# Moving the expert weights' conversion copies, the first modulation matmuls and the attention helper units in a two-layer diffusion block

**Profile.** The page is one execution under the profiler, slowest core; times in us unless marked ns, Lnnn a source line. Parts: engine busy times, 40 slices in busy tenths (PEclk is TensorE's granted clock), DMA queues, the critical chain, the costliest instruction groups (busy, mean ns, idle before and its releaser), DMA issues.

```text
span 3946.8 us, 59616 instructions; the slowest of 8 cores (3892.9 to 3946.8 us)
## 1 busy us (share of the span) xinstructions
PE 3351.2 (85%) x20843; PEld 1920.0 (49%) x20843; DVE 1639.9 (42%) x3102; ACT 1437.4 (36%) x2214; POOL 455.5 (12%) x466
## 2 busy tenths in 40 slices
PE   4787888882699999768888886379999999999998
PEld 2343333331245554223333333257777777777776
DVE  1444777762244445443777754212222222222222
ACT  2544687871421111543588854011111111111111
POOL 0000101101001000000101013221111111111111
PEclk9898999996799999889999987689999999999999
DMA  7233699999939451701599999721664445344211
GB/s 156 62 49 71 73 109 97 101 109 150 187 58 132 82 88 35 96 11 47 59 109 110 111 123 189 211 68 23 203 209 151 146 148 188 108 129 171 55 28 22
DMA packets 218481, 421.95 MB, mean 107 GB/s; under 512 B 32240, under 2 KB 152432, under 8 KB 210928
## 3 DMA queue, kind: packets, MB, share of 16 engines
q0 software_dynamic: 187584, 347.16, 52.7%
q1 hardware_dynamic: 30608, 70.98, 6.2%
HBM read 833.89 MB, written 192.73 MB: 260 GB/s over the span
## 4 chain that ended last, share of the span: by engine, by line
PE 67%; DVE 9%; ACT 8%; issue 6%; another core or an unknown queue 5%; DMA 3%; POOL 0%; DVEq 0%; ACTq 0%; SPq 0%; POOLq 0%
PE psall L244 67%; ACT pt L271 2%; DVE rec L309 2%; DMA out<-xrow 2%; DMA xin<-x 1%; ACT L271 1%; DVE t L298 1%; DVE tmp L298 1%; DVE oe L305 1%; DVE xT L298 1%; ACT sq L271 1%; ACT sqq L271 1%; ACT hb L271 1%; DVE kf L305 1%
## 5 line engine op out<-in xcount | busy, mean ns | idle before, releaser
L244 PE MATMUL psall<-hTt,wb 128*128 128x256 bf16 x8096 | 912.4, 273 | 84.9 <-DMA wb<-wsc,wix 39.0
L244 PEld LDWEIGHTS psall<-hTt,wb 128*128 128x128 bf16 x8096 | 792.8, 98 | 207.9 <-issue 89.8
L275 DVE TENSOR_TENSOR aT<-sg,psall 128x256 bf16<-128x256 f32 x506 | 213.2, 421 | 1096.7 <-PE psall L244 988.8
L271 ACT ACTIVATE pt<-psall,rk 128x1024 bf16<-128x1024 f32 (+1 forms) x592 | 619.5, 1092 | 124.5 <-PE psall L244 122.6
L271 ACT ACTIVATE sg<-psall 128x256 f32<-128x256 f32 (+1 forms) x524 | 204.7, 391 | 1067.4 <-PE psall L244 993.4
L244 PE MATMUL psall<-wb,aT 128*128 128x512 bf16 x2024 | 459.2, 379 | 0.0
L244 PE MATMUL psall<-hT,wr 128*128 128x512 bf16 (+1 forms) x1760 | 353.5, 361 | 97.0 <-DMA wr<-ffn_w_down 91.6
L244 PE MATMUL psall<-pt,va 128*128 128x512 bf16 x1168 | 363.1, 389 | 51.2 <-DVE oe L305 50.6
L244 PE MATMUL psall<-qf,kf 96*128 96x512 bf16 x1168 | 358.1, 387 | 16.4 <-ACT pt L271 11.9
L244 PEld LDWEIGHTS psall<-hT,wr 128*128 128x128 bf16 x1760 | 172.5, 98 | 269.1 <-issue 105.3
L244 PEld LDWEIGHTS psall<-wb,aT 128*128 128x128 bf16 x2024 | 198.0, 98 | 209.6
(11 more groups left out here) (237 smaller groups left out, 3037.9 us busy)
## 6 DMA issues: line engine op xcount, KB each, us to landing
wsc<-moe_w_gate POOLq DMA_DIRECT2D x40, 1024.0 KB, 71.3
wsc<-moe_w_up POOLq DMA_DIRECT2D x40, 1024.0 KB, 80.2
wsc<-moe_w_down POOLq DMA_DIRECT2D x40, 1024.0 KB, 90.0
wb<-wsc SPq DMA_DIRECT2D x5, 3072.0 KB, 33.7
adab<-ada_w POOLq DMA_DIRECT2D x24, 512.0 KB, 6.9
adab<-ada_w POOLq DMA_DIRECT2D x8, 1536.0 KB, 12.5
hs<-zt SPq DMA_DIRECT2D x23, 520.0 KB, 27.6
hld<-hs SPq DMA_DIRECT2D x23, 520.0 KB
```

Of the source, the lines that this page charges most:

```text
L244: return s.op("pe", lambda: nc.tensor.matmul(out.ap, lhsT=lhsT.ap, rhs=rhs.ap, start=start, stop=stop), reads=[lhsT, rhs], writes=[out])
L271: return s.op("act", lambda: nc.scalar.activation(out=out.ap, in_=in_.ap, func=func, **kw), reads=rd, writes=wr)
L275: return s.op(eng, lambda: e.tensor_tensor(out=out.ap, in0=a.ap, in1=b.ap, op=op), reads=[a, b], writes=[out])
```

**Starting point.**

| | us |
|---|---|
| median of 3 runs | 3950.11 |
| range of the runs | 3942.51 to 4266.55 |
| profiled execution, its own time | 3947.81 |
| its span, slowest core | 3946.8 |
| TensorE matmul busy | 3351.2 (85%) |
| VectorE busy | 1639.9 (42%) |
| ScalarE busy | 1437.4 (36%) |

**Reference program.**

```python
def _attend(q, k, v):
    # bidirectional softmax attention, swept over 128-query blocks
    # q (B, S, H, Dqk), k (B, T, H, Dqk), v (B, T, H, Dv) -> (B, S, H * Dv)
    b, s, h, d = q.shape
    nb = s // Q_BLOCK
    scale = d ** -0.5
    qb = jnp.moveaxis(q.reshape(b, nb, Q_BLOCK, h, d), 1, 0)

    def block(qblk):
        sc = jnp.einsum('bqhd,bkhd->bhqk', qblk, k).astype(jnp.float32) * scale
        p = jax.nn.softmax(sc, axis=-1).astype(v.dtype)
        return jnp.einsum('bhqk,bkhd->bqhd', p, v)

    o = lax.map(block, qb)  # (nb, B, Q_BLOCK, H, Dv)
    return jnp.moveaxis(o, 0, 1).reshape(b, s, h * v.shape[-1])

def _swiglu(h, wg, wu, wd):
    return (jax.nn.silu(h @ wg) * (h @ wu)) @ wd

def _moe_swiglu(h, router_w, wg, wu, wd):
    # top-2-of-8 routed SwiGLU experts; softmax over the two selected logits
    b, s, d = h.shape
    t = h.reshape(b * s, d)
    logits = (t @ router_w).astype(jnp.float32)
    top_v, top_i = lax.top_k(logits, TOP_K)
    w = jax.nn.softmax(top_v, axis=-1)
    gates = jnp.einsum('nk,nke->ne', w, jax.nn.one_hot(top_i, N_EXPERTS, dtype=jnp.float32)).astype(h.dtype)
    out = jnp.zeros_like(t)
    for e in range(N_EXPERTS):
        out = out + gates[:, e:e + 1] * _swiglu(t, wg[e], wu[e], wd[e])
    return out.reshape(b, s, d)

def reference(x, c, ctx, c_ctx, ada_w, ada_b, mix_norm_g, ffn_norm_g, w_in, q_lat_g, kv_lat_g, w_uq, w_ukv,
              q_norm_g, k_norm_g, conv_w, conv_b, conv_ln_g, conv_ln_b, w_out, ffn_w_gate, ffn_w_up, ffn_w_down,
              router_w, moe_w_gate, moe_w_up, moe_w_down):
    rows = x.shape[1] // GRID_W
    rope = _axial_rope(rows)  # latent tokens only; context tokens carry no position
    for l in range(DEPTH):
        last = l == DEPTH - 1
        sx = _modulation(c, ada_w[l], ada_b[l])                 # six (B, 1, D)
        sc = _modulation(c_ctx[None, :], ada_w[l], ada_b[l])    # six (1, 1, D)

        # context side: reads only context tokens
        hc = _adaln(ctx, mix_norm_g[l], sc[0], sc[1])
        if last:
            kv_cols = hc @ w_in[l][:, OFF_CKV:OFF_CONV]
            k_c, v_c = _mla_keys_values(kv_cols[..., :KV_LORA], kv_cols[..., KV_LORA:],
                                        w_ukv[l], kv_lat_g[l], k_norm_g[l], None)
        else:
            cols_c = hc @ w_in[l]
            k_c, v_c = _mla_keys_values(cols_c[..., OFF_CKV:OFF_KR], cols_c[..., OFF_KR:OFF_CONV],
                                        w_ukv[l], kv_lat_g[l], k_norm_g[l], None)
            mix_c = _mixer_out(cols_c, k_c, v_c, None, w_uq[l], q_lat_g[l], q_norm_g[l],
                               conv_w[l], conv_b[l], conv_ln_g[l], conv_ln_b[l], w_out[l])
            ctx_next = ctx + sc[2] * mix_c
            ctx_next = ctx_next + sc[5] * _channel_mixer(
                _adaln(ctx_next, ffn_norm_g[l], sc[3], sc[4]), l,
                ffn_w_gate, ffn_w_up, ffn_w_down, router_w, moe_w_gate, moe_w_up, moe_w_down)

        # latent side: reads all latent tokens plus all context tokens
        hx = _adaln(x, mix_norm_g[l], sx[0], sx[1])
        cols_x = hx @ w_in[l]                                   # (B, S, IN_COLS)
        k_x, v_x = _mla_keys_values(cols_x[..., OFF_CKV:OFF_KR], cols_x[..., OFF_KR:OFF_CONV],
                                    w_ukv[l], kv_lat_g[l], k_norm_g[l], rope)
        k_all = jnp.concatenate([k_x, k_c], axis=1)             # (B, S + CTX_LEN, H, QK_HEAD)
        v_all = jnp.concatenate([v_x, v_c], axis=1)
        mix_x = _mixer_out(cols_x, k_all, v_all, rope, w_uq[l], q_lat_g[l], q_norm_g[l],
                           conv_w[l], conv_b[l], conv_ln_g[l], conv_ln_b[l], w_out[l])
        x = x + sx[2] * mix_x
        x = x + sx[5] * _channel_mixer(
            _adaln(x, ffn_norm_g[l], sx[3], sx[4]), l,
            ffn_w_gate, ffn_w_up, ffn_w_down, router_w, moe_w_gate, moe_w_up, moe_w_down)

        if not last:
            ctx = ctx_next
    return x

```

**Patch.**

- Casts: 13 instead of 18 in layer 0's attention and 14 in layer 1's; the others move to both layers' projections (three and four), layer 1's convolution (two), both Fourier stages (one each), and layer 0's channel mixer (eight instead of six). None is left behind attention in layer 1.
- Attention: in a step that ends a query block, the next head's preparation unit is issued behind the value matmuls and the copies of the sums, and no normalising operation is taken from the list in that step.
- Start: the modulation matmuls of each 128 rows of `ada_w` are issued behind the transposes of one x tile, instead of all behind the last; x's transposes leave PSUM bank 0 to them. The `rope` and `d256` loads come behind the x loads on channels of their own.
- Late x halves are copied out of PSUM by VectorE alone, instead of by VectorE and ScalarE in turn, and their loads have channels of their own.

```diff
--- before.py
+++ after.py
@@ -455,8 +455,6 @@
     P.dma("sp", vecs[:, :], vecs_d, cconst)
     P.dma("sp", identf[:, :], identf_d, cconst)
     P.dma("sp", cb[:, :], cb_d, cconst)
-    P.dma("sp", rope[:, :], rope_d, cconst)
-    P.dma("sp", d256[:, :, :], d256_d.rearrange("(i p) c -> p i c", p=128), cconst)
     identb = lambda a=128, b=128: cb[0:a, 0:b]
     ones = lambda a=128, b=128: cb[0:a, 128:128 + b]
     permv = cb[0:96, 256:352]
@@ -928,18 +926,21 @@
             xin = [P.alloc("xin", [128, D], F32) for _ in range(4)]
             cx = [P.chan("xin%d" % i_) for i_ in range(4)]
             tiles = [(x_d, i, xT, i * 128) for i in range(16)] + [(ctx_d, i, cT, i * 128) for i in range(2)]
-            def x_half(n, half, bk, xt, xo):
+            def x_half(n, half, bk, xt, xo, ev=("dve", "act")):
                 (src, i, dst, t0) = tiles[n]
                 for q in range(4):
                     P.transpose(ps[:, bk, q * 128:(q + 1) * 128], xt[:, xo + q * 128:xo + (q + 1) * 128], identf[:, :])
                 src_v = ps[:, bk, :].w(lambda a: a.rearrange("p (q t) -> p q t", q=4))
-                P.copy(dst[:, half * 4:half * 4 + 4, t0:t0 + 128], src_v, eng=("act" if half else "dve"))
+                P.copy(dst[:, half * 4:half * 4 + 4, t0:t0 + 128], src_v, eng=ev[half])
 
             for n in range(8):
                 P.dma("sp", xin[n % 4][:, :], x_d[n * 128:(n + 1) * 128, :], cx[n % 4])
                 for half in range(2):
-                    x_half(n, half, (2 * n + half) % 8, xin[n % 4], half * 512)
+                    x_half(n, half, 1 + (2 * n + half) % 7, xin[n % 4], half * 512)
+                ada_mm(0, n, adab[n], 0, 0, 16)
             P.release(*xin)
+            P.dma("sp", rope[:, :], rope_d, P.chan("rope"))
+            P.dma("sp", d256[:, :, :], d256_d.rearrange("(i p) c -> p i c", p=128), P.chan("d256"))
             late = [(n, half) for n in range(8, 18) for half in range(2)]
             xlq = []
 
@@ -947,16 +948,14 @@
                 if len(xlq) < len(late):
                     m_ = len(xlq)
                     n, half = late[m_]
-                    P.dma("sp", xh[m_ % 4][:, :], tiles[n][0][tiles[n][1] * 128:(tiles[n][1] + 1) * 128, half * 512:(half + 1) * 512], cx[m_ % 4])
+                    P.dma("sp", xh[m_ % 4][:, :], tiles[n][0][tiles[n][1] * 128:(tiles[n][1] + 1) * 128, half * 512:(half + 1) * 512], P.chan("xh%d" % (m_ % 4)))
                     xlq.append(m_)
 
             def xl_half(m_):
                 n, half = late[m_]
-                x_half(n, half, nb(), xh[m_ % 4], 0)
+                x_half(n, half, nb(), xh[m_ % 4], 0, ("dve", "dve"))
                 xl_load()
 
-            for k in range(8):
-                ada_mm(0, k, adab[k], 0, 0, 16)
             ada_fin(0, 0, 0, 16)
             P.release(*adab)
             xh = [P.alloc("xh", [128, 512], F32) for _ in range(4)]
@@ -1071,7 +1070,7 @@
         for f in mk_adaln(0):
             f()
         for si in range(len(streams)):
-            if l == 1 and 1 <= si <= 3:
+            if l == 1 and si <= 3:
                 cast()
             nxt = mk_adaln(si + 1) if si + 1 < len(streams) else []
             if l == 0 and si + 2 < len(streams):
@@ -1091,6 +1090,8 @@
                 f()
                 if ui == 6:
                     ada_rest()
+                    if l == 0 and 1 <= si <= 3:
+                        cast()
                 want = min(len(nxt), len(nxt) * (ui + 1) // (len(un) - 2))
                 while done < want:
                     nxt[done]()
@@ -1155,6 +1156,8 @@
             if k >= 1:
                 conv_b(cjobs[k - 1][1], cjobs[k - 1][2], cjobs[k - 1][3], k - 1)
             ada_rest()
+            if l == 1 and k in (0, 2):
+                cast()
         P.release(dg, ypx, ypc)
         while adk0[0] < 16 and l == 0:
             ada_rest()
@@ -1379,8 +1383,9 @@
         pend = {}
         small = []
         perh = len(its) // NH
-        cstep = (len(its) - 36) // 18
-        cat = set(range(3, 3 + 18 * cstep, cstep))
+        ncast = 14 if last else 13
+        cstep = (len(its) - 40) // ncast
+        cat = set(range(3, 3 + ncast * cstep, cstep))
         for t in range(len(its) + LA):
             if t in cat:
                 cast()
@@ -1404,12 +1409,19 @@
                     P.act(pt[t % 3][:, :].w(lambda a: a.rearrange("p (b c) -> p b c", b=2)), ps[:, bs:bs + 2, :], AF.Exp, scale=rk[hp][:, j:j + 1])
                 else:
                     P.act(pt[t % 3][:, 0:nq], ps[:, bs, 0:nq], AF.Exp, scale=rk[hp][:, j:j + 1])
-                if (h + 1) in pend:
-                    if t + 3 < len(its) and its[t + 3][0] == h + 1:
-                        pend.pop(h + 1).flush()
+                hn = h + 1
+            u = t - LA
+            ends = u >= 0 and its[u][4] == its[u][6] - 1
+
+            def prep_tick():
+                if t < len(its) and hn in pend:
+                    if t + 3 < len(its) and its[t + 3][0] == hn:
+                        pend.pop(hn).flush()
                     else:
-                        pend[h + 1].tick()
-            u = t - LA
+                        pend[hn].tick()
+
+            if not ends:
+                prep_tick()
             if u >= 0:
                 h, qi, q0, nq, ki, j, nk = its[u]
                 hp = h % 2
@@ -1432,7 +1444,9 @@
                                 small.append(lambda o_=o_, rc=rc, no=no, p_=p_, c0=c0, h=h:
                                              P.tt(mixa[no:no + 64, h // 2, c0 + p_ - 128:c0 + p_ + 128],
                                                   o_[no:no + 64, p_ - 128:p_ + 128], rc[no:no + 64, :], ALU.mult))
-            if small:
+            if ends:
+                prep_tick()
+            elif small:
                 small.pop(0)()
         for f_ in small:
             f_()
@@ -1553,7 +1567,7 @@
                     if jobn >= 1 and bi in (1, 3):
                         ada_next()
                     if jobn <= 3 and bi == 1:
-                        cast(2 if jobn <= 1 else 1)
+                        cast(2)
                 if jobn == len(groups) - 2:
                     P.release(wr[jobn % 2])
                     w_in_next[0] = w_in_load(1)
```

**Predicted.** Attention was taken as bound by TensorE, its two long idle places by the DMA queue carrying the casts. Terms of 85 + 85 + 15 + 5 - 15 = 175 us took 3950 to 3775 us, range 3715 to 3855.

**Outcome.** Faster: a run takes 3.6% less time than it did.

| | before | after |
|---|---|---|
| median, us | 3948.49 (4 runs) | 3809.65 (4 runs) |
| profiled execution, its own time, us | 3947.81 | 3792.03 |
| its span, slowest core, us | 3946.8 | 3791.0 |
| TensorE matmul busy, us | 3351.2 (85%) | 3335.3 (88%) |

The ratio of after to before is 0.9638, with a 95% interval of 0.9593 to 0.9683. The medians differ by 139 us. Both medians take in a run far above the rest (4266.55 us before, 4156.5 us after), which the ratio leaves out.

What follows compares the result with a forecast made beforehand.

Steps and rivals of the forecast that it cites:

- The wait behind layer 0's attention: End of layer 0's attention: TensorE's 91.6 us wait for channel-mixer weights, behind queued casts, shrinks; 85 us off.
- The router and the start of the experts: Behind layer 1's attention: the cast backlog slows router row stores and the following wait; 40 of 60 plus 45 of 78 us.
- Attention: Both attention stages: the sums' copies hold TensorE 53.9 us; only the unit's work ahead of them goes, 15 us off.
- The sum itself: Whole kernel: 85 + 85 + 15 + 5 - 15 = 175 us off, so 3950 becomes 3775 us.
- What is given back: Layer 0's projections, attention weights and Fourier tables: loads queue behind or meet the moved casts; 15 us lost.
- The start: Start of the kernel: the change there gives about 5 us.
- The strongest way to a slower kernel: Casts delay weights 29 us at some eight places, experts wait on gathers: about 3950 to 3990 us; slower 0.03.

**Why the prediction was right: the casts' backlog, with errors that cancelled.**

The main cause of the 139 us is that the weight casts no longer pile up on GpSimd's DMA queue at the end of the two attention stages. With the casts' new places alone the kernel went from 3951 to 3865 us (ratio 0.9796, interval 0.972 to 0.9871), 86 of the 139 us: the wait behind layer 0's attention lost 80 us, and the stretches ahead of the experts 63. Most of the rest is the new order in attention, which is worth something only beside the new casts. The forecast was 3775 us; its range, 3715 to 3855, held the 3810 measured, but its terms were off in both directions, and that they cancelled in part is luck.

- **The wait behind layer 0's attention, forecast -85 us: right.** It was said that the first channel-mixer weights wait behind casts left over on the queue. Before, GpSimd issued these weights at 935 us, behind the last cast and 64 us after attention had ended. From the end of attention to the first channel-mixer matmul the time went from 128.4 to 49.8 us, -78.5. With five of those casts moved to the end of layer 1's attention and nothing else changed, the same stretch lost 79.7 us, and the place that got them gained 144.0. So a cast costs 28.8 us where it is left over; the forecast had read 29 from 19 casts in 560 us. In the kernel after, the weights are issued at 812 us, 36 us before attention ends, and not near 876 as the forecast had it.
- **The router and the start of the experts, forecast -85 us: mechanism right, size too large.** It was said that the router's row stores and the start of the experts wait behind the casts left over at the end of layer 1's attention. The two stretches lost 32.9 and 31.9 us, 65 together. The row stores left the chain of waits that ends last, as said; on core 3 their median time from issue to landing went from 14.9 to 2.6 us. Part of the rest is a wait on an unknown queue on the slower die: in the kernel after, the first expert matmul came 177 to 182 us after the output projection's start on cores 0 to 3, and about 138 on cores 4 to 7. On core 3 the chain has pieces of 22.26 and 16.29 us there. What holds those four cores wasn't settled. It is not the whole error: cores 4 to 7, which don't have this wait, lost about 72 us of the 85, the others about 60.
- **Attention, forecast -15 us: the term that was mis-sized.** It measured -36.4 us in layer 0 and -9.1 in layer 1, 45 together. The forecast took only part of the 53.9 us that TensorE waited, in both layers, for VectorE to copy the attention sums out of PSUM, and put the clock at nothing. In layer 0 these waits went from 31.9 us in 23 to 7.4 in 10, but the clock came back too. Before, its mean was 0.95 (1.00 is 2.4 GHz, 0.50 is 1.2): ten stays of 3.4 or 6.8 us at the lower level, each begun within 3.3 us of the start of a wait of 1.69 to 2.45 us for these copies. After, it is 1.00, and the same matmuls are busy for 358.41 us instead of 378.33. So 20 of the 36 us are clock, and 16 are idle time. With the new order alone, under the old casts, layer 0's attention took 403.0 us at the same 1.00; with the new casts alone it took 439.2 at 0.96. So this gain is the order's. The Trainium skill, in "TensorE: Matmul & The Clock Gate", section "A second HAM failure mode: psum-queue depth-cycling", describes a kernel whose TensorE idles briefly between groups of matmuls so often that its clock swings between the two levels. The stays of layer 0 agree with that. Layer 1 does not: there the waits for the copies fell too, from 21.1 us in 28 to 0.4 in 2, but the clock stayed near where it was (0.98 before, 0.97 after) and only idle time was saved.
- **The sum itself treated the terms as independent, and they are not.** The new order alone took 36.8 us off layer 0's attention and the kernel still took 3948 us (ratio 1.0007, interval 0.9984 to 1.0031): on core 3 the weights behind the last cast were issued at 927 us instead of 935 and the channel mixer's first matmul came at 1003 instead of 1009, so TensorE waited 122.3 us for them instead of 91.6. Beside the new casts the order is worth some 43 us, by the difference between the casts alone and the whole change: 35.8 in layer 0's attention (439.2 to 403.4) and 6.9 in layer 1's (409.6 to 402.7). The forecast's addition was right only because the casts moved in the same change.
- **What is given back, forecast +15 us: too small.** It was said that the casts in their new places hold up modulation weights and Fourier tables. Layer 0's projections grew by 15.4 us and the Fourier stages by 10.4 and 9.9, 36 us together. With the casts alone the three grew by 22.5, 10.6 and 11.7, so the casts are the cause, as was said, and the rest of the change took some of it back. The waits say through what, for 24 of the 36 us: on core 3 those for modulation weights `adab` went from 9.9 to 19.2 us, and there are new ones of 8.1 and 7.0 us for the Fourier tables `dft`. The tables come on SyncE's queue and the casts on GpSimd's, and they still met: the tables' median times from issue to landing went from 6.2 and 7.7 us to 20.3 and 19.4. The Trainium skill, in "DMA: Bandwidth & Descriptors", section "Issuing engines are not separate DMA queues", says that DMAs of all issuing engines run on the same 16 DMA engines and interleave; the longer landings and the two `dft` waits, which the kernel before did not have, agree.
- **The start, forecast -5 us: -1.6.** With the modulation matmuls among the transposes TensorE is ready sooner, and then waits 14.8 us for the projection's weights `w_in`, a wait that was not there before. This load sets the end of the start.
- **The strongest way to a slower kernel** was said to be casts that hold up weights by 29 us at some eight places, with experts that wait on their own gathers. The casts held loads up, but the stages grew by 36 us in all, and the experts' start got faster.

The stretches add up to about -150 us: -78.5, -65, -45 and -2, against +36 and +5 in the channel mixer. They are of the two profiled executions, which are 156 us apart; the medians are 139 apart. Attention came out 30 us better than forecast, the experts' start 20 us worse and what is given back 21 us worse.

**What to carry to other kernels.**

A queue of background copies has a deadline wherever a foreground load of the same queue follows: count copies times the time of one (here 28.8 us) against the length of the stage, and leave room for the load before the stage ends. While that queue sets a stage's end, speeding up the stage's compute is worth nothing, so a compute edit that measures as no change should be measured again once the queue is short enough. Short waits that recur in a matmul loop should be priced with the clock as well: read the granted clock and the busy time of the same matmuls beside the idle time, and the length of each wait beside the sum.

**What the runs showed of the hardware that was not expected.**

- About as many waits, but shorter ones, went with a full clock. In layer 0's attention on core 3 the seven longest groups of TensorE's waits held 91 waits before and 90 after, 58 and 44 us in all. Before, waits of up to 2.5 us went with ten falls of the clock and a mean of 0.95. After, with none over 1.22 us until the last 2 us, though with new ones for the copies of the keys (17.0 us in 25), the mean was 1.00. In layer 1 the clock fell behind idle times of 1.46 and 1.70 us before, and of 0.93 and 1.21 us after.
- The engine that issues the casts stops for long: GpSimd stood 145.66 us ahead of one cast's issue at the end of layer 0's attention in the kernel before, and 159.34 us at the end of layer 1's with five casts moved there, with nothing shown that it waited for. Stops as long stand inside layer 0's attention in both kernels (162.16 and 152.19 us before, 155.43 after), where no wait of TensorE was longer than 2.6 us; at a stage's end the weight loads or the router's work on GpSimd stood behind them. A queue with no room left fits this; no run shows that by itself.
- The two dies differ where the DMA engines are full at the experts' start: from the output projection's start to the first expert matmul, 177 to 182 us on cores 0 to 3 against 138 on cores 4 to 7 in the kernel after, and 180 to 183 against 138 to 141 with the casts alone. Full DMA engines alone don't explain it: on core 5 their share was 0.99 from 2380 to 2400 us and TensorE was busy for 19.98 of the 20. The cause stays open.
